# Gate and up of the feed-forward as seven half-size products, with weight sums made on GpSimd

### What is the reference?

```python
def _layer(...):
    ...
    x = x + jnp.concatenate([o_gla, o_swa.astype(x.dtype)], axis=-1) @ w_o
    h = _rmsnorm(x, norm_ffn)
    x = x + (jax.nn.silu(h @ w_gate) * (h @ w_up)) @ w_down
```

### What does the change do?

Ten of a layer's eleven passes compute gate and up by seven products of half size in place of eight (Strassen's scheme in Winograd's form). Halves are: rows of D_MODEL 0 to 3 and 4 to 7 (KH = 4 blocks), tokens 0 to 527 and 528 to 1055 (HALF = 528), and the two hidden blocks f = 0, 1. Each product is 4 blocks by 3 terms by two quarters of QT = 264 columns, accumulated in three pairs of banks (BANK_OF, PHASE_OF) so that two later products add to what lies in a bank already. Token differences t_hi, t_lo (3 x 4 blocks x 528) are made once per layer by VectorE and ScalarE during the first pass, which stays as it was; the last of them replaces f_hi and f_lo of blocks 0 to 3, tokens 528 on, during its down stage. GpSimd makes the weight sums w_s1, w_s2 (in asb's place) and one in place in w_raw. Weights are rounded, split and counted by half units; the slots of w_hi and w_lo hold four halves. The hardware loop has two passes per turn (e = 0, 1). VectorE adds kept products (suv) to the banks on the way out; down takes tile 2 first (DOWN). Several semaphores are joined: set_up now counts consts and norm_final, which is issued right behind it, and the tables and w_gk2 share one. The clearing of asb moves into each layer.

```diff
+PRODUCTS = 7
+BANK_OF = (0, 1, 2, 1, 0, 1, 2)
+PHASE_OF = (0, 0, 0, 1, 1, 2, 1)
+PHASES = (2, 3, 2)
+DOWN = ((0, 2), (0, 0), (0, 1), (1, 0), (1, 1), (1, 2))
...
             sp.dma_start(const[:], consts).then_inc(set_up, 16)
+            sp.dma_start(gfin, norm_final).then_inc(set_up, 16)
             tables_in(0)
-            sp.dma_start(gfin, norm_final).then_inc(fin_in, 16)
...
+                    parts = (SW_UNITS * e - 1, SW_UNITS * e, SW_UNITS * e + 5, SW_UNITS * e + 7,
+                             SW_UNITS * e + PRODUCTS + 5, SW_UNITS * e + PRODUCTS + 7)
...
+                def parts_low(i, e, q, n):
+                    done = U_FF + FF_UNITS + SW_UNITS * e + (q + 1 if q < 2 * PRODUCTS else PRODUCTS + 1 + q // 2)
+                    pool.wait_ge(S.w_high, i * (2 * SW_UNITS) + done)
+                    for m in range(q, q + n):
+                        s, h = sw_half(l, e, m)
+                        part = sw_source(l, e, m)
+                        for a in range(0, KH * P, LOW):
+                            b = KH * P * h + a
+                            low = nc.gpsimd.tensor_tensor(w_lo[:, s, b:b + LOW], part[:, a:a + LOW],
+                                                          w_hi[:, s, b:b + LOW].bitcast(f32), ALU.subtract)
+                    low.then_inc(S.w_ready, 1)
+                def combined(out, a, b, op):
+                    for o in range(0, KH * P, LOW):
+                        last = nc.gpsimd.tensor_tensor(out[:, o:o + LOW], a[:, o:o + LOW], b[:, o:o + LOW], op)
+                    last.then_inc(S.w_sum, 1)
+                def split_pass(i, e):
+                    for pair in range(2):
+                        u0, u1 = sw_unit(e, 2 * pair), sw_unit(e, 2 * pair + 1)
+                        q, sums_done = PRODUCTS * pair, 8 * e + 4 * pair
+                        a11, a12 = raw_half(l, u0, 0), raw_half(l, u0, 1)
+                        a21, a22 = raw_half(l, u1, 0), raw_half(l, u1, 1)
+                        parts_low(i, e, q, 1)
+                        pool.wait_ge(S.w_loaded[u1 % RING],
+                                     i * (16 * 2 * FF_UNITS // RING) + 16 * (u1 // RING + 1))
+                        pool.wait_ge(S.w_ready, i * (2 * SW_UNITS) + (U_FF + FF_UNITS + SW_UNITS * e + q + 1))
+                        combined(w_s1[:], a21, a22, ALU.add)
+                        pool.wait_ge(S.w_sum, i * 16 + (sums_done + 1))
+                        combined(w_s2[:], w_s1[:], a11, ALU.subtract)
+                        parts_low(i, e, q + 1, 1)
+                        pool.wait_ge(S.w_ready, i * (2 * SW_UNITS) + (U_FF + FF_UNITS + SW_UNITS * e + q + 2))
+                        combined(a11, a21, a11, ALU.subtract)
+                        parts_low(i, e, q + 2, 1)
+                        parts_low(i, e, q + 3, 1)
+                        combined(w_s2[:], a12, w_s2[:], ALU.subtract)
+                        for n in range(4, PRODUCTS):
+                            parts_low(i, e, q + n, 1)
+                    for j in range(2):
+                        parts_low(i, e, 2 * PRODUCTS + 2 * j, 2)
...
+                def seven(i, e, final=False):
+                    for pair in range(2):
+                        for n in range(PRODUCTS):
+                            q, kind = PRODUCTS * pair + n, BANK_OF[n]
+                            pe.wait_ge(S.w_ready, i * (2 * SW_UNITS) + (U_FF + FF_UNITS + SW_UNITS * e + q + 1))
+                            if e == 0 and pair == 0 and n in (1, 6):
+                                pe.wait_ge(S.t_made, T_DVE if n == 1 else T_DVE + 3 * KH)
+                            s, h = sw_half(l, e, q)
+                            hi, lo = moving(n)
+                            for xx in range(2):
+                                b = 2 * kind + xx
+                                tq = slice(QT * xx, QT * (xx + 1))
+                                pe.wait_ge(S.ff_free[b], i * (2 * VISITS[kind]) + sw_free(e, kind, visit(pair, n)))
+                                for k in range(KH):
+                                    last = passes(ff_acc[b][:, 0:QT], s, KH * h + k, hi[:, k, tq], lo[:, k, tq],
+                                                  k == 0 and PHASE_OF[n] == 0, k == KH - 1, resumed=True)
                                 last.then_inc(S.acc_full, 1)
...
+                        if m < 2:
+                            pe.wait_ge(S.hid_ready, i * 16 + (2 * NTT + 8 * e + 6 + 2 * m))
...
+                def rounded_part(i, e, q):
+                    if q >= 4:
+                        act.wait_ge(S.acc_full, i * (2 * SW_GROUPS) + sw_count(e, 2 * (q - 4 + 1)))
+                    else:
+                        act.wait_ge(S.acc_full, i * (2 * SW_GROUPS) + sw_count(e, (q // 2 - 1) * KC * NTT // 2))
+                    if q < 2 * PRODUCTS:
+                        pair, n = divmod(q, PRODUCTS)
+                        u = sw_unit(e, 2 * pair + (n == 6))
+                        made = (0, 2, 3, 1, 0, 4, 0)[n]
+                    else:
+                        u, made = sw_unit(e, 4 + (q - 2 * PRODUCTS) // 2), 0
+                    if made:
+                        act.wait_ge(S.w_sum, i * 16 + (8 * e + 4 * pair + made))
+                    else:
+                        act.wait_ge(S.w_loaded[u % RING], i * (16 * 2 * FF_UNITS // RING) + 16 * (u // RING + 1))
+                    s, h = sw_half(l, e, q)
+                    high = nc.scalar.activation(w_hi[:, s, KH * P * h:KH * P * (h + 1)], sw_source(l, e, q), ACT.Copy)
+                    if q < 2 * PRODUCTS or q % 2 == 1:
+                        high.then_inc(S.w_high, 1)
...
+                for j in range(2):
+                    last_difference_high(2 * j)
+                    last_difference_high(2 * j + 1)
+                    rounded_part(0, 0, 2 * j)
+                    rounded_part(0, 0, 2 * j + 1)
...
+                            hid_first = pair == 1 and n == 5
+                            if not hid_first:
+                                rounded_part(i, e, q + 4)
...
+                def differences(k):
+                    if k > 0:
+                        dve.wait_ge(S.t_made, 6 * k)
+                    nc.vector.tensor_tensor(tw[:, 0], x[:, k, HALF:T], x[:, k, 0:HALF],
+                                            ALU.subtract).then_inc(S.t_made, 1)
+                    dve.wait_ge(S.t_high, 5 * k + 1)
+                    nc.vector.scalar_tensor_tensor(tw[:, 3], x[:, k, HALF:T], p_("g_ffn", k), tw[:, 1],
+                                                   ALU.mult, ALU.subtract).then_inc(S.t_made, 1)
+                    dve.wait_ge(S.t_high, 5 * k + 2)
...
+                    def hidden_part(j, n, bank_n, part, f, half, needs):
+                        dve.wait_ge(S.silu_scaled, i * 8 + (2 * NTT + 4 * e + needs))
+                        for xx in range(2):
+                            full(1, n, xx)
+                            if part == 2:
+                                evacuated_to(1, xx, 1, 3)
+                            dve.wait_ge(S.hid_ready, i * 16 + (2 * NTT + 8 * e + 2 * j + xx - 1))
+                            if part is None:
+                                nc.vector.tensor_tensor(fsum[:, xx], ff_acc[xx][:, 0:QT],
+                                                        silu2[:, f, quarter(half, xx)],
+                                                        ALU.mult).then_inc(S.ff_free[xx], 1)
+                            else:
+                                plus(fsum[:, xx], 1, bank_n, xx, part)
+                        if part is not None:
+                            for xx in range(2):
+                                evacuated_to(BANK_OF[bank_n], xx, 1, bank_n)
+                                nc.vector.tensor_tensor(fsum[:, xx], fsum[:, xx], silu2[:, f, quarter(half, xx)],
+                                                        ALU.mult).then_inc(S.scaled, 1)
+                        for xx in range(2):
+                            dve.wait_ge(S.hid_high, i * 16 + (2 * NTT + 8 * e + 2 * j + xx + 1))
+                            nc.vector.tensor_tensor(hid_lo[:, f, quarter(half, xx)], fsum[:, xx],
+                                                    hid_hi[:, f, quarter(half, xx)].bitcast(f32),
+                                                    ALU.subtract).then_inc(S.hid_ready, 1)
+                    kept_sum(0, 1)
+                    kept_sum(0, 3)
+                    gate_part(3, 2, 2, 1, 1)
+                    gate_part(4, 4, None, 0, 0)
+                    gate_part(5, 5, 0, 0, 1)
+                    silu_part(0, 1, 1)
+                    gate_part(6, 6, 1, 1, 0)
+                    silu_part(1, 0, 0)
+                    silu_part(2, 0, 1)
+                    kept_sum(1, 1)
+                    silu_part(3, 1, 0)
+                    kept_sum(1, 3)
+                    hidden_part(0, 3, 2, 2, 1, 1, 1)
+                    hidden_part(1, 4, 4, None, 0, 0, 2)
+                    hidden_part(2, 5, 5, 0, 0, 1, 3)
```

(32 more changed lines are left out.)

512 lines of the change are left out of this document (344 added, 168 removed).

### What did one profiled run look like?

The page is one execution under the profiler, slowest core; times in us unless marked ns, Lnnn a source line. Parts: engine busy times, 40 slices in busy tenths (PEclk is TensorE's granted clock), DMA queues, the critical chain, the costliest instruction groups (busy, mean ns, idle before and its releaser), DMA issues.

```text
span 2539.1 us, 38756 instructions
## 1 busy us (share of the span) xinstructions
PE 2447.9 (96%) x15280; PEld 2350.1 (93%) x15280; DVE 1117.8 (44%) x2267; ACT 741.9 (29%) x1716; POOL 640.6 (25%) x855
## 2 busy tenths in 40 slices
PE   6999899999999999999999999999999999999997
PEld 5877788999999999999998787899999999999996
DVE  5746575333333333333474666642333333333334
ACT  4136454321111111111331555543111111111113
POOL 5211012422222222222341110133222222222224
PEclk9999998999999999999999999999999999999998
DMA  3310102111111111111131001021111111111112
GB/s 136 126 34 26 34 21 76 59 42 50 42 50 41 47 43 43 47 43 48 60 123 48 26 26 34 21 100 42 47 45 45 45 43 48 41 50 41 50 42 77
DMA packets 47236, 130.99 MB, mean 52 GB/s; under 512 B 4288, under 2 KB 21888, under 8 KB 46336
## 3 DMA queue, kind: packets, MB, share of 16 engines
q1 hardware_dynamic: 38208, 110.91, 12.7%
q10 hardware_dynamic: 8928, 18.71, 2.0%
HBM read 117.18 MB, written 14.45 MB: 52 GB/s over the span
## 4 chain that ended last, share of the span: by engine, by line
PE 92%; DVE 3%; ACT 3%; issue 1%; POOL 1%; DMA 0%; SPq 0%; DVEq 0%; ACTq 0%; POOLq 0%; PEldq 0%
PE acc L643 18%; PE acc L644 17%; PE acc L645 17%; PE pair_a L643 7%; PE pair_a L644 7%; PE pair_a L645 7%; PE single L644 3%; PE single L643 3%; PE single L645 3%; PE pair_a L825 1%; PE single L808 1%; ACT prob_t L1160 1%; PE acc L875 1%; PE single L862 1%; PE pair_b L797 1%
## 5 line engine op out<-in xcount | busy, mean ns | idle before, releaser
L573 POOL TENSOR_TENSOR w_lo<-w_raw,w_hi 128x256 fp32r<-128x256 f32 x744 | 535.7, 751 | 1791.9 <-ACT w_hi L990 1791.9
L643 PE MATMUL acc<-h_hi,w_hi 128*128 128x384 f32 (+1 forms) x1200 | 408.6, 340 | 27.8 <-DVE h_lo L1369 9.4
L644 PE MATMUL acc<-h_lo,w_hi 128*128 128x384 f32 (+1 forms) x1200 | 397.2, 331 | 0.0
L645 PE MATMUL acc<-h_hi,w_lo 128*128 128x384 f32 (+1 forms) x1200 | 395.9, 330 | 0.0
L643 PE MATMUL acc<-f_hi,w_hi 128*128 128x384 f32 (+1 forms) x1056 | 343.6, 325 | 3.1 <-PEq L928 3.1
L644 PE MATMUL acc<-f_lo,w_hi 128*128 128x384 f32 (+1 forms) x1056 | 341.2, 323 | 0.0
L645 PE MATMUL acc<-f_hi,w_lo 128*128 128x384 f32 (+1 forms) x1056 | 340.1, 322 | 0.0
L643 PEld LDWEIGHTS acc<-h_hi,w_hi 128*128 128x128 f32 x1200 | 232.8, 194 | 45.5 <-DVE h_lo L1369 11.7
L989 ACT ACTIVATE w_hi<-w_raw 128x512 fp32r<-128x512 f32 x186 | 116.0, 624 | 542.7 <-PE single L645 408.9
L1706 DVE TENSOR_TENSOR silu_g<-acc,sums 128x384 f32<-128x384 f32 x132 | 69.3, 525 | 424.5 <-PE acc L645 413.0
L643 PE MATMUL pair_a<-f_hi,w_hi 128*128 128x384 f32 x704 | 238.5, 339 | 0.0
(11 more groups left out here) (239 smaller groups left out, 4603.0 us busy)
## 6 DMA issues: line engine op xcount, KB each, us to landing
w_raw<-units SPq DMA_DIRECT2D x186, 512.0 KB, 3.5
park<-x ACTq DMA_DIRECT2D x2, 2640.0 KB, 17.1
x<-park ACTq DMA_DIRECT2D x2, 2640.0 KB, 9.2
y_t<-x SPq DMA_DIRECT2D x4, 768.0 KB, 4.5
rope<-tables SPq DMA_DIRECT2D x2, 1056.0 KB, 7.7
s<-state_in ACTq DMA_DIRECT2D x4, 512.0 KB, 5.3
state_s<-s SPq DMA_DIRECT2D x2, 1024.0 KB, 5.4
x<-x_t SPq DMA_DIRECT2D x2, 768.0 KB, 5.8
```

Of the source, the lines that this page charges most:

```text
L573: low = nc.gpsimd.tensor_tensor(w_lo[:, s, a:a + LOW], w_raw[:, s, a:a + LOW], w_hi[:, s, a:a + LOW].bitcast(f32), ALU.subtract)
L643: nc.tensor.matmul(out, wh, hi, start=first, stop=False)
L644: nc.tensor.matmul(out, wh, lo, start=False, stop=False)
L645: return nc.tensor.matmul(out, wl, hi, start=False, stop=last)
```

### How fast was the old version?

| | |
|---|---|
| median of 3 runs | 2541.32 us |
| the profiled execution | 2540.92 us, its span 2539.1 us |
| TensorE (PE) busy, matmuls | 2447.9 us, 96%, 15280 |
| weight loads (PEld) busy | 2350.1 us, 93% |
| VectorE (DVE) / ScalarE (ACT) / GpSimd (POOL) busy | 1117.8 / 741.9 / 640.6 us |
| mean granted TensorE clock | 0.985 |

### What was expected?

The prediction took TensorE's matmuls as the bound (busy 96% of the span). It summed 2540.9 - 103 (narrower matmuls) + 28 (port clash) + 1.2 (last differences) + 0.5 (start) to about 2467 us, range 2434 to 2500.

### Did it help?

New time over old: 0.963, so faster.

The changed kernel takes 2447.57 us (median of 4 runs, 2443.92 to 2449.36) against 2541.39 us for the kernel before beside it: a ratio of 0.963, 95% interval 0.961 to 0.965, 94 us less. The profiled execution took 2446.66 us, its span 2444.9, at a mean granted clock of 0.983. The forecast was 2467 with a range of 2434 to 2500; what came lies inside the range, but under the 2450 to 2482 of the forecast's own case and nearer to rival A (2440), in which the clash of GpSimd with VectorE costs nothing.

What follows compares the result with a forecast made beforehand.

Steps and rivals of the forecast that it cites:

- the forecast's own case: GpSimd's burst delays VectorE's last hidden part, TensorE waiting 1.4 us per pass; 2450 to 2482 us, likeliest 2467, chance 0.43.
- rival A: At the stage's end, GpSimd's burst and VectorE's quarters miss each other, so no lasting clash; 2440 us, chance 0.25.
- if the port clash costs no wait: Sign of a wrong forecast: VectorE and GpSimd excluding each other at SBUF causes no TensorE wait, against 1.4 us per pass.
- clash at the stage's end: Before down's second group, GpSimd's burst of four blocks VectorE's SBUF-only instructions; TensorE waits 1.4 us per pass, 28 in all.
- feeding the weights: GpSimd's sums and low parts stay hidden under the products; cost 0, tightest at product 9 with 1 to 1.5 us left.
- last differences in pass one: In pass one's down stage they stop VectorE; the first product's second quarter waits some 0.6 us, 1.2 for two layers.
- start: At kernel start, set_up now also needs norm_final, issued behind const; 0.5 us more, bounds 0 and 3.2.
- TensorE's share: Gate and up become 336 matmuls of 264 columns at 0.1229 us, 41.3 for 46.45 us a pass; 103 us less.
- the bound I had taken from 8-column matmuls, 0.117: Bare weight load on TensorE as lower bound for a 264-column step: 336 x 0.117 = 39.3 us, 143 us less.
- rival C: TensorE's 264-column matmuls cost what 288 columns do, 44.8 us per pass, only 33 us less; about 2510 us, chance 0.07.
- rival D: GpSimd becomes the bound through longer instructions, above 1.22 us each; at 1.33, 4.1 us per pass more, 2622 us, chance 0.03.
- The 2.1 us a pass: TensorE's wait at the stage's end if GpSimd blocks VectorE for its full recorded length; total 14 us above the forecast.

Runs made afterwards that it cites:

- Run 5: Changed kernel with each 264-column matmul split into two of 132, each with its own weight load (results not kept); ran once, 3534.89 us.
- Run 6: Changed kernel with GpSimd computing every weight sum twice, the first time into a scratch buffer; 2628.34 us, 1.034 of the kernel before.
- Run 3: Changed kernel with both quarters of a hidden part waiting for the second quarter's group before their first sum; 2469.10 us.
- run 4: Changed kernel with both quarters' sums waiting for the second group, and GpSimd's second pair of down parts held until the last hidden part is ready; 2448.15 us.
- Runs 2: Changed kernel with ScalarE's roundings of last differences moved ahead of later weight roundings in pass one's down stage; 2445.04 us.
- run 10: Changed kernel with TensorE's loop written out, ScalarE's last-difference roundings moved earlier, and VectorE's last difference subtraction put behind the next addition; 2433.76 us.
- run 1: Changed kernel with TensorE's hardware loop over the passes written out as straight code; 2439.72 us, 0.960 of the kernel before.

### Why was the prediction right, and which step was off?

The total came inside the range and near rival A; the likeliest case, with its clash, did not come. The prediction had named "if the port clash costs no wait" as a sign of being wrong, and that sign came. That the total is right is in part luck, as the terms show.

The sum, term by term, with what the profiles give:

| term of the prediction | forecast | measured |
|---|---|---|
| 336 steps of 264 columns, 20 passes | -103 (0.1229) | -112 (0.1216) |
| clash at the stage's end | +28 | 0 |
| feeding the weights | 0, margin 1 to 1.5 | 0, margin 1.3 |
| last differences in pass one | +1.2 | +6.9 |
| turns of TensorE's loop | not thought of | +9.4 |
| start | +0.5 | +0.3 |
| all | 2467 | 2446.7 |

The measured terms add up to 2540.9 - 95.4 = 2445.5, 1.2 off the profiled execution's 2446.7.

**TensorE's share** was right in kind. The line through 384 and 288 columns gave 0.1229; the step fell a little below it. Run 5 shows that the bound I had taken from 8-column matmuls, 0.117, is no floor: steps of 0.111 at a granted clock of 1.00 exist. The prediction's rival C, a step of 0.1334 at 264 columns, is out.

**Feeding the weights.** I put the tight place at product 9 with 1 to 1.5 us left. Timelines of GpSimd and TensorE in the changed kernel:

```profile
734.79 1.93 POOL L704 TENSOR_TENSOR w_lo<-w_raw,w_hi 128x256 fp32r<-128x256 f32 x2 [0.74 <-ACT w_hi L1461]
```

```profile
738.02 0.28 PE L754 MATMUL pair_a<-t_hi,w_hi 128*128 128x264 f32 x1
```

The low half ends at 736.72 and is used at 738.02: 1.3 us. Run 6 spends it, and TensorE stops at products 8 and 9. What rival D described, GpSimd as the bound and a kernel slower than before, is that run, with GpSimd on the chain for 36%; it got there by more instructions and not, as D had it, by longer ones. GpSimd's total was 1113 us, not 1050, since its instructions too are longer when the two meet (L704 has a mean of 0.81 us in the loop; four alone took 2.82).

**The clash** is the step that failed. The mechanism stood: L2110 with two inputs in SBUF has a mean of 507 ns and L2114 of 640, while L2058, with one in PSUM, keeps 430. Groups by line from 600 to 1200, changed kernel:

```profile
L2114 DVE TENSOR_TENSOR hid_lo<-fsum,hid_hi 128x264 fp32r<-128x264 f32 x75 | 45.0, 640 | 9.0 <-ACT hid_hi L1560 6.3
...
L2110 DVE TENSOR_TENSOR fsum<-fsum,silu 128x264 f32<-128x264 f32 x56 | 26.1, 507 | 0.0
...
L2058 DVE TENSOR_TENSOR fsum<-pair_a,suv 128x264 f32<-128x264 f32 x28 | 12.0, 428 | 0.0
```

GpSimd's burst was where I put it, and TensorE's demand too: 3.26 us behind the stage's end, forecast 3.2. What I had wrong was the start of VectorE's row of four. I let both sums wait for the last group and had them done at 42.3, 1.0 behind the stage's end, although the first quarter's group is complete half a product earlier. In the trace VectorE takes up that sum as soon as it is done with the part before, 0.24 ahead of the stage's end. The products begin at 753.14, 0.55 behind it, the second is under way when the burst begins at 753.50, and both keep their time (0.77 together). So two of the four instructions meet the burst and not all four, and the last part is ready 3.1 us behind the stage's end, not 4.6. There are 0.17 us to spare. Run 3 moves that start by 0.44 us (its edit covers the first sum of all four parts) and gets 0.74 us of wait a pass and 1.08 us of time (21.5 / 20); run 4 shows that without the burst the same lateness is free. So the clash was priced too high as well: in run 3 it adds 1.6 us to the four instructions (1.31 and 1.85 against 2 x 0.77), 0.4 for each and not 0.55. (My alternation had used 0.45 for three of the four; with 0.55 throughout it gives 1.7 us a pass and about 2473.) The 2.1 us a pass that I had worked out for a block of the full recorded length did not come in either run.

**Pass one's last differences.** I named the mechanism, ScalarE's roundings behind a weight sum, and gave it 0.6 us a layer. It took two gaps, 2.52 and 0.92 over the usual step in layer one, and 2.52 and 0.87 in layer two. I had counted how far the additions fall behind but not that VectorE's own three steps lengthen beside GpSimd (L2014 1.13 for 0.71), nor the rounding that VectorE waits out each time. Runs 2 and 10 take the two causes out one by one.

**Turns of the loop.** No step of mine covered them; the change made the body two passes long, and the profile of before could show no gap, as its body was short. Six gaps of 1.42 to 1.78 us from start to start cost 8.8 us over the usual step, 9.4 with the first step behind each, which is 0.1 longer; run 1 gave back 8.

So the total was near by errors of opposite sign: a wait of 28 us that was not there and 9 us more from the step on one side, 15 us of gaps that were not in the sum on the other.

### What carries over to other kernels?

Where a chain of short instructions races a burst on another engine, take each link's start from the group that it really needs; a start 0.44 us later in each of 20 passes was worth 20 us here. When a change lengthens the body of a hardware loop, price its jumps back: read the first instruction behind the turn and look for idle time that no semaphore ended. An engine that waits for another with useful work queued behind the wait should do that work first, as VectorE does in run 10.

### What was not expected of the hardware?

- A jump back in TensorE's loop costs 1.3 to 1.8 us (start to start, less a step) when the body is long (two or three passes of the kernel before, two of the changed one) and nothing when it is one pass; with two passes of the old kernel the place of the body in the program decided whether a layer's turns paid.
- Matmuls of 132 columns with a full weight load each go every 0.111 us at a granted clock of 1.00, and such a stream was granted 0.50 in stretches (0.868 in the mean), while the 264-column stream held 1.00 inside the passes.
- In layer one of run 6, each of TensorE's waits of 2.4 to 3.3 us inside the products was followed by about 4 us at a granted clock of 0.50, so that the 2.46 us wait cost 1.5 us more than its length; behind the waits of 0.9 to 1.7 us the clock stayed at 1.00.
- An operation on VectorE with one operand in PSUM kept its time beside GpSimd (430 ns); those with both in SBUF took up to 0.96 us in place of 0.43.
